# A two-layer mixer and MoE kernel: the last expert pair's rows combined on TensorE, and the pool projection walked by token tiles

### What does this kernel compute?

```python
for i in range(2):
    h = rmsnorm(x, g_mix[i])
    if i == 0:
        z = h @ w_in_mla[0]            # attention mixer
        mix = mla_mixer(...)
    else:
        z = h @ w_in_pool[0]           # 1024 -> 1024, "the pool projection"
        mix = multiscale_pool(z[..., :768], w_pool_mix[0], pool_scale[0])
    xa = memory_cross_attention(qc, mem_k, mem_v)
    x = x + jnp.concatenate([mix, xa], axis=-1) @ w_o[i]
    # 32 experts, each token takes 2 of them
    x = x + hierarchical_moe(rmsnorm(x, g_ffn[i]), ...)
return rmsnorm(x, g_final)
# hierarchical_moe: y = y + comb[:, e:e+1] * ((silu(t @ w_gate[e]) * (t @ w_up[e])) @ w_down[e])
```

### What does the change do?

- GpSimd scatters the rows of pairs 0 to 14 only. At the start 8 MB of zeros are written to both tables. During pair 15 ScalarE's queue asks for the table, and each `rows_in` tile is waited for by VectorE directly.
- Pair 15's rows stay in SBUF. The router also makes marks (token by slot) for the last pair, times the token's weight; TensorE turns them in pair 0, and after pair 15 it multiplies them by the pair's rows, 8 matmuls of 512 columns in float32, whose results VectorE adds to `X`.
- The pool projection goes tile by tile: each token tile is turned from unnormed `X`, split and projected, and the norm's factor is applied to the product. Its order on VectorE interleaves the table's rows, the last pair's rows, the low parts of the weights, and the splits.
- In the overflow branch, late rows are added separately (not taken with these inputs). Some semaphores are merged, and the pool weights come as two halves.

```diff
@@ block.sync
+            sp.wait_ge(sem("constants"), 4)
+            for l in range(2):
+                z = zeros.rearrange("p (a n) -> p a n", a=1).to_broadcast([P, 2 * NT, D])
+                sp.dma_start(y_dram[l].rearrange("(a p) n -> p a n", p=P), z).then_inc(sem("cleared"), 16)
...
-                sp.wait_ge(sem("moe_done"), l + 1)
-                for t in range(NT):
-                    for j in range(2):
-                        sp.dma_start(YL[t][:, j, :], y_dram[l][j * S + t * P:j * S + (t + 1) * P, :])\
-                            .then_inc(sem(f"rows_in_{t}"), 16)
                 if l == 0:
                     sp.wait_ge(sem("gu_full"), PAIRS)
+                    sp.wait_ge(sem("x_moe"), 1)
                     load_out(sp, 1)
-                    sp.wait_ge(sem("y_full"), PAIRS - 2)
+                    sp.wait_ge(sem("x_moe"), NT - 1)
@@ block.gpsimd
                 for i in range(PAIRS):
                     if i + 4 < PAIRS:
                         gather(i + 4)
-                    scatter(i)
+                    if i + 1 < PAIRS:
+                        scatter(i)
@@ block.scalar, experts
+                    if i == 0:
+                        act.wait_ge(sem("marks_T"), l + 1)
+                        act.activation(HOT, bank(3), ACT.Copy).then_inc(sem("marks_copied"), 1)
                     hidden_turned(i)
+                    if i == PAIRS - 1:
+                        for b in range(2):
+                            act.wait_ge(sem(f"scattered_{b}"), 16 * SCATTERED[b] * (l + 1))
+                        for t in range(NT):
+                            for j in range(2):
+                                act.dma_start(YL[l][t][:, j, :], y_dram[l][j * S + t * P:j * S + (t + 1) * P, :])\
+                                    .then_inc(sem(f"rows_in_{t}"), 16)
                     rows_out(i)
@@ block.scalar, behind the experts of layer 0 (norm_squares(3) now holds split(4..7), TOK_HI and projected(0))
-            for k in range(KD):
+            for k in range(KD // 2):
                 split(k)
             norm_squares(3)
-            norm_turned(3)
@@ block.vector, router: the marks of the last pair
+                dve.scalar_tensor_tensor(out=LM, in0=AB[:, :, e], scalar=-float(S), in1=bank(7, NT, E)[:, :, e],
+                                         op0=ALU.mult, op1=ALU.add)
+                link(dve.tensor_tensor(LW2, A12[:, :, e], wide(w, P, 2 * NT, PAIR), ALU.mult))
+                link(dve.tensor_tensor(LW, LW2[:, 0:NT, :], LW2[:, NT:, :], ALU.add))
+                link(dve.scalar_tensor_tensor(out=last, in0=s, scalar=-float(S), in1=m, op0=ALU.add, op1=ALU.is_equal))
+                dve.tensor_tensor(last, last, w, ALU.mult).then_inc(sem("marks"), 1)
@@ block.vector, behind the experts
+                def scattered_rows(t):
+                    dve.wait_ge(sem(f"rows_in_{t}"), 16 + 32 * (l + 1))
+                    for j in range(2):
+                        link(dve.scalar_tensor_tensor(out=X[:, t, :], in0=YL[l][t][:, j, :], scalar=wtok[:, j, t:t + 1],
+                                                      in1=X[:, t, :], op0=ALU.mult, op1=ALU.add))
+                def last_rows(t):
+                    for j in range(2):
+                        dve.wait_ge(sem("combined"), 2 * NT * l + 2 * t + j + 1)
+                        part = X[:, t, j * 512:(j + 1) * 512]
+                        ins = dve.tensor_tensor(part, bank(COMB_AT[t] + j), part, ALU.add)
+                    ins.then_inc(sem("x_moe"), 1)
                 if l == 0:
-                    for k in range(KD - 2):
-                        split(k, KD + k + 1, w_pool, POOL_LO)
-                for t in range(NT):
-                    (rows of the table for t, then norm_tile(2 * l + 3, t - 1))
-                norm_tile(2 * l + 3, NT - 1)
+                    low_parts(0, 2)
+                scattered_rows(0)
+                last_rows(0)
+                scattered_rows(1)
+                if l == 0:
+                    turned(0)
+                    last_rows(1)
+                    norm_tile(3, 0)
+                    low_parts(2, KD)
+                    turned(1)
+                    norm_tile(3, 1)
+                    for t in (2, 3):
+                        scattered_rows(t)
+                        last_rows(t)
+                else:
+                    last_rows(1)
+                    norm_tile(5, 0)
+                    for t in (2, 3):
+                        scattered_rows(t)
+                        last_rows(t)
+                        norm_tile(5, t - 1)
+                    norm_tile(5, NT - 1)
@@ block.tensor, experts
+                    if i == 0:
+                        pe.wait_ge(sem("marks"), 2 * l + 2)
+                        for t in range(NT):
+                            ins = pe.transpose(bank(3)[:, t * P:(t + 1) * P], LAST[:, t, :], ident[:, :])
+                        ins.then_inc(sem("marks_T"), 1)
...
+                for t in range(NT):
+                    for j in range(2):
+                        pe.matmul(bank(COMB_AT[t] + j), HOT[:, t * P:(t + 1) * P], YS[:, (PAIRS - 1) % 2, j * 512:(j + 1) * 512],
+                                  start=True, stop=True).then_inc(sem("combined"), 1)
@@ block.tensor, pool projection
-            norm_turned(3)
-            project([(TOK_HI, W_HI), (TOK_HI, POOL_LO), (TOK_LO, W_HI)], ...)
+            def pool_project(t):
+                pe.wait_ge(sem("tok_lo"), KD + 2 * t + 2)
+                if t < 2:
+                    pe.wait_ge(sem("x_moe"), t + 2)
+                elif t == 2:
+                    pe.wait_ge(sem("x_moe"), NT)
+                ...
+                for part in range(2):
+                    for j in range(2):
+                        for k in range(4 * part, 4 * part + 4):
+                            if t == 0 and j == 0:
+                                pe.wait_ge(sem("w_hi"), KD + k + 1)
+                            for tokens in (TOK_HI, TOK_LO):
+                                pe.matmul(bank(ZP_AT[t] + j), tokens[:, t, k, :], W_HI[:, k, j * 512:(j + 1) * 512], ...)
+                    if part == 0 and t + 1 < NT:
+                        turn_tokens(t + 1)
+                for j in range(2):
+                    for k in range(KD):
+                        if t == 0 and j == 0:
+                            pe.wait_ge(sem("w_lo"), KD + k + 1)
+                        ins = pe.matmul(bank(ZP_AT[t] + j), TOK_HI[:, t, k, :], POOL_LO[:, k, j * 512:(j + 1) * 512], ...)
+                    ins.then_inc(sem("zp_full"), 1)
+            turn_tokens(0)
+            for t in range(NT):
+                pool_project(t)
```

More of the change, by code:

```diff
@@ L221, in program @@
         ORDER = ((0, 1, 2), (1, 0, 2))
-        YL = [view(HT, 0, 2, D), view(HT, 2 * D, 2, D), view(T, 0, 2, D), view(T, 2 * D, 2, D)]
+        XNflat = XN[:, :, :].rearrange("p t n -> p (t n)")
+        YL = [[view(XNflat, 0, 2, D), view(WEflat, 2 * RB + KD * D, 2, D), view(WEflat, 2 * RB + KD * D + 2 * D, 2, D),
+               view(XNflat, 2 * D, 2, D)], [view(WIN, 2 * D * t, 2, D) for t in range(NT)]]
+        YX = [view(WEflat, 2 * D * t, 2, D) for t in range(NT)]
+        HOT = view(T, 4864, S)
+        zeros = view(T, 2816, D)
         gain = view(T, 4352, D)
@@ L242, in program @@
         FIRST_ROWS = view(T, 4096, D)
+        LAST = FIRST
+        LM = view(T, 2944, NT, PAIR)
+        LW2 = view(T, 2952, 2 * NT, PAIR)
+        LW = view(T, 2968, NT, PAIR)
         PM = view(T, 1600, 2 * NT, E)
@@ L468, in _ @@
             link(pool.memset(kr_tok, 0.0))
+            link(pool.memset(zeros, 0.0))
             pool.memset(stat[:, 48:49], 0.0).then_inc(sem("constants"), 1)
@@ L502, in _ @@
             kr = ZS[:, :, QR + KVR:ZA]
[L503 to L507, removed]
+            pool.tensor_copy(kr_tok[:, :, 0:ROPE], kr).then_inc(sem("wh_ready"), 1)
+            pool.tensor_copy(kr_tok[:, :, NOPE:NOPE + HALF], kr[:, :, HALF:]).then_inc(sem("wh_ready"), 1)
+            pool.tensor_copy(kr_tok[:, :, NOPE + HALF:QKD], kr[:, :, 0:HALF]).then_inc(sem("wh_ready"), 1)
+            pool.wait_ge(sem("w_qkv_in"), 48)
             for k in range(KQ):
@@ L526, in _ @@
                 g = GN[:, 3 + l, :].rearrange("p (k a) -> p k a", a=1)
-                pool.tensor_tensor(WR[:, l], WR[:, l], wide(g, P, KD, NR), ALU.mult).then_inc(sem("wr_ready"), 1)
+                pool.tensor_tensor(WR[:, l], WR[:, l], wide(g, P, KD, NR), ALU.mult).then_inc(sem("wh_ready"), 1)
             for k in range(KD):
@@ L575, in scatter @@
                     g, b = PAIRS * l + i, i % 2
+                    if i == 0:
+                        pool.wait_ge(sem("cleared"), 16 * 4)
                     pool.wait_ge(sem("ys_act"), g + 1)
@@ L593, in _ @@
                 with pool.If(rounds > 0):
-                    pool.wait_ge(sem("slot_cleared"), 16 * 2)
+                    pool.wait_ge(sem("cleared"), 16 * 4)
                     pool.wait_ge(sem("slot_pos_ready"), l + 1)
```

(106 more changed lines are left out.)

132 lines of the change are left out of this document (70 added, 62 removed).

### What does the profiler show before the change?

One profiled execution on the slowest core, in us unless ns is written; L12 is line 12 of the kernel. 1 busy time (PEld: TensorE's weight loads), 2 busy tenths in 40 slices (PEclk: granted clock), 3 DMA queues, 4 the chain that ended last, 5 costly groups with the idle time before them and its releaser, 6 DMA issues. The chain is left out here.

```text
span 949.4 us, 12000 instructions
## 1 busy us (share of the span) xinstructions
PE 782.4 (82%) x4884; PEld 513.5 (54%) x4884; DVE 308.7 (33%) x599; ACT 242.9 (26%) x534; POOL 138.7 (15%) x166
## 2 busy tenths in 40 slices
PE   4998989899999997777770798899899997777850
PEld 3676445578765554443430687488655553444420
DVE  4146676913521111101017814513521111111106
ACT  4245666602211111101015404502211111111102
POOL 4010010400121111110005400200121110100000
PEclk9999999999999999999995799999999999999995
DMA  9800000075799999999987300185799999999926
GB/s 330 288 1 1 0 1 1 1 287 223 280 361 419 419 419 420 420 419 421 421 362 286 107 1 1 37 369 215 310 342 421 419 421 419 419 420 421 413 110 260
DMA packets 53049, 258.29 MB, mean 272 GB/s; under 512 B 13922, under 2 KB 14978, under 8 KB 27904
## 3 DMA queue, kind: packets, MB, share of 16 engines
q1 hardware_dynamic: 43808, 241.18, 62.5%
q0 software_dynamic: 9184, 16.31, 4.9%
HBM read 250.51 MB, written 23.20 MB: 288 GB/s over the span
## 5 line engine op out<-in xcount | busy, mean ns | idle before, releaser
L1644 PE MATMUL bank<-WE,T 128*64 128x256 f32 x1408 | 158.4, 380 | 25.1 <-DMA WE<-in_w_expert_up_dram 12.5
L1644 PEld LDWEIGHTS bank<-WE,T 128*64 128x64 f32 x1408 | 105.2, 137 | 84.2 <-issue 24.5
L1195 DVE TENSOR_TENSOR T<-bank,T 128x256 f32<-128x256 f32 x32 | 13.6, 424 | 246.3 <-ACT T L864 246.2
L1657 PE MATMUL bank<-WE,T 128*64 128x512 f32 x352 | 80.4, 598 | 15.5 <-ACT T L871 13.7
L578 POOL DMA_INDIRECT expert_rows<-T,SIDX x32 | 32.1, 1003 | 394.3 <-DVE T L1202 394.3
L1644 PE MATMUL bank<-WIN,T 128*64 128x256 f32 x640 | 72.4, 381 | 17.1 <-DMA WIN<-in_w_expert_gate_dram 9.0
L864 ACT ACTIVATE T<-bank 128x256 f32<-128x256 f32 x32 | 12.3, 384 | 249.6 <-PE bank L1644 249.6
L1644 PEld LDWEIGHTS bank<-WIN,T 128*64 128x64 f32 x640 | 47.5, 137 | 45.6 <-issue 16.4
L1202 DVE COPY T<-bank 128x512 f32<-128x512 f32 x32 | 22.1, 691 | 137.7 <-PE bank L1657 137.7
L1657 PEld LDWEIGHTS bank<-WE,T 128*64 128x64 f32 x352 | 25.0, 136 | 55.7 <-issue 38.2
L878 ACT ACTIVATE T<-bank 128x512 f32<-128x512 f32 x32 | 19.1, 597 | 134.0 <-PE bank L1657 134.0
(11 more groups left out here) (290 smaller groups left out, 1228.8 us busy)
## 6 DMA issues: line engine op xcount, KB each, us to landing
WE<-in_w_expert_gate_dram SPq DMA_DIRECT2D x44, 1024.0 KB, 23.9
WE<-in_w_expert_up_dram SPq DMA_DIRECT2D x44, 1024.0 KB, 22.8
WE<-in_w_expert_down_dram SPq DMA_DIRECT2D x44, 1024.0 KB, 23.1
WIN<-in_w_expert_gate_dram SPq DMA_DIRECT2D x20, 1024.0 KB, 24.4
WIN<-in_w_expert_up_dram SPq DMA_DIRECT2D x20, 1024.0 KB, 23.1
XN<-in_w_expert_down_dram SPq DMA_DIRECT2D x20, 1024.0 KB, 22.8
WE<-in_w_o_dram SPq DMA_DIRECT2D x4, 2048.0 KB, 24.2
xn_rows<-HT SPq DMA_DIRECT2D x8, 512.0 KB, 2.8
```

Of the source, the lines that this page charges most:

```text
L1644: ins = pe.matmul(out_[half(e), :], XGT[:, b, k, half(e)], units[e][:, k * FE:(k + 1) * FE], start=(k == 0), stop=(k == KD - 1))
L1657: ins = pe.matmul(bank(6 + j)[half(e), :], AT[:, k, half(e)], units[e][:, k * D + j * 512:k * D + (j + 1) * 512], start=(k == 0), stop=(k ...
```

### How long did it take before?

| | |
|---|---|
| median of 3 runs | 951.87 us (950.51 to 953.2) |
| the profiled execution's own time, and its span | 951.11 us, 949.4 us |
| busy: TensorE (PE), VectorE (DVE), ScalarE (ACT), GpSimd (POOL) | 82%, 33%, 26%, 15% |
| mean granted TensorE clock | 0.964 of full speed |
| bytes moved | 258.29 MB, 272 GB/s over the span |

### Faster or slower?

Run time went down by 1.6%.

The changed kernel takes 936.78 us (median of 4 runs, 933.76 to 939.3) against 951.64 us before (also 4 runs); the ratio is 0.9841, with a 95% interval of 0.9809 to 0.9874. The profiled executions have spans of 934.8 and 949.4 us, 14.6 us apart.

The account below looks back on a forecast made before the run. Expert stages were taken as bound by the weight stream and hardly touched; behind pair 15 VectorE sets the pace. 951.9 - 10.5 (layer boundary) - 2 (end of layer 1) + 1.5 (marks) = 941 us, range 933 to 949.

Parts of the forecast that it names:

- the two places of the gain: Two stretches behind pair 15, TensorE idle and VectorE setting the pace: layer boundary 10.5 us less, end of layer 1 net 2.
- The layer boundary: Pair 15 of layer 0 to the pool projection's end: tiles start near 517 and 532, end near 567 not 577.6, 10.5 us less.
- What sets the start of tile 1: Pool projection: VectorE's new order, through the third tile's rows (another 4.0 us), releases tile 1 near 532 us.
- The end of layer 1: After pair 15: VectorE's 9.71 us wait for table rows nearly all goes, 2 may remain; 8 adds cost 5.5; net 2 less.
- The marks and the zeros: Router and pair 0, each layer: marks, four transposes and a copy cost 1.5 us for both layers; zeros travel in idle queues.
- The way to a slower kernel that I named: Pair 15: ScalarE's requests 5 us late per layer; projection largely at half clock, 10 us or more; near 956; slower 0.08.
- The sum: Whole kernel: 951.9 less 10.5 (boundary) and 2 (end of layer 1), plus 1.5 (marks), gives 941 us.

### Why the forecast of a gain held, and where its sizes were off

The time fell from 951.64 to 936.78 us; 941 was forecast, with 933 to 949 as the range. The direction and the two places of the gain were named rightly, the forecast gain of 10.9 us was too small by a quarter against 14.9.

- **The layer boundary, the main cause.** The forecast was that with the pool projection walked tile by tile, tile 0 starts near 517 us, tile 1 near 532, and the projection ends near 567, 10.5 us earlier. The trace shows 516.9, 531.85 and 566.6, in a kernel whose copy of pair 15 came 1.7 us later than before. Counted from VectorE's copy of pair 15 the stretch went from 80.4 to 67.3 us, 13.1 less (12.3 less in a second execution). That the tile order makes it is shown by taking it away: with all four tiles turned and split before the first matmul, and all else kept, the stretch took 88.7 us and the kernel 955.02 us. With pair 15 sent through the table again and the tile order kept, it took 68.0 us, as the changed kernel beside it did (68.1). The boundary's term was mis-sized, 10.5 us for 13.1. The end before was read 0.4 us early (577.6 is the start of the last matmul, which ends at 578.0). VectorE began the low parts of the weights 5.2 us after the copy and not 6.3 as before, which I had kept; in a second execution it was 6.2, so this 1.1 us is partly the luck of one execution. From there to the start of tile 1 it took 27.4 us and not 28.1. The last three tiles took 34.7 us, where 34 was forecast and 35 stood between the two times given (532 and 567).
- **What sets the start of tile 1.** I put it on VectorE's chain alone, and that step was wrong; that 532 us was met was in part luck. The start is set by a loop through three engines: TensorE turns tile 1 behind the first half of tile 0's products, ScalarE copies, VectorE splits and adds the rows of the third tile. From that turn to the start of tile 1 it took 8.5 us in both executions of the changed kernel, and in the three variants that kept the products for pair 15 and the tile order. In the profiled execution VectorE waited 1.1 us for ScalarE's copy in this loop, in a second execution not at all. Without two of the eight low parts VectorE had 2.4 us less to do, and the wait was 2.3 us; tile 1 started 31.7 us after the copy (32.6 and 33.4 in the changed kernel), where VectorE's chain alone would have given 30.0 to 30.6 (an estimate from the 2.4 us).
- **The end of layer 1.** Forecast: the wait for the table's rows, 9.7 us, nearly all saved but for 2 us, against 8 adds of 0.69; net 2 us. Measured: 27.2 to 24.1 us, 3.1 less. The wait that remains is 1.39 us and the adds take 10.3 us for 16, 0.645 each, 5.2 for eight: 9.71 - 1.39 - 5.2 = 3.1. With pair 15 through the table again this stretch was 28.0 us beside 24.0, and the kernel took 942.48 us beside 937.3. The mis-sized terms are the wait left (2 us for 1.39) and the adds (5.5 us for 5.2), and the difference of 2.2 us was rounded down to 2.
- **The marks and the zeros.** I charged 1.5 us for both layers. From the first gate product of pair 0 to its down product, 9.37 us became 9.81 in layer 0, and 9.38 became 9.81 in layer 1: 0.9 us in all. It does not show at the end of the experts: from the first gate product to the copy of pair 15 layer 0 took 231.4 us before and 231.5 after, and the whole stage up to the copy in layer 1 took 341.2 and 341.1 (342.9 in a second execution, so less than about 2 us could not be told there). The 8.4 MB of zeros travel between 45 and 67 us, where the queues had been idle, and the attention's first score matmul is at 100.5 us, 100.3 before.
- **The way to a slower kernel that I named** came in part, and hidden. ScalarE's eight requests took 6.8 us in layer 0, and its half of pair 15's copy came 3.55 us after VectorE's. With SyncE asking instead the two halves came together, but VectorE then waited 3.9 us for the rows, the boundary took 66.4 us and the kernel 937.09 us, as the changed one beside it (937.3). Until the rows landed there, the queues were full: DMA share 1.01 at 405 GB/s. The half clock came too, but not for most of the projection: it lasted 5.7 us at the start of tile 0, where the matmuls started 0.43 us apart instead of 0.23, so the 13 of that stretch lost some 2.6 us (an estimate). From 522.6 us on the granted clock was 1.00.
- **The sum.** By the traces: +1.7 - 13.1 - 0.1 - 3.1 = -14.6 us. Of the 1.7 us, for which the forecast had no term, 1.6 stand before the experts: the granted clock was 0.62 in 3.7 us before the first output projection, which began at 195.9 us and not at 194.3. In a second execution of the same kernel it was 1.00 there and the projection began at 194.3. Four of seven profiles of the changed kernel and its variants have this fall, the one profile of the kernel before has not. In the attention the change merges semaphores and adds a wait of VectorE for the zeros; whether it has a part in the fall is open.

Up to 1.6 us of the boundary's gain may come from a collision that is gone; this is argued from the traces and was not tested by itself. Before the change the last two low parts of the weights stood on VectorE behind the splits of all tokens, and one took 3.42 us beside a subtraction on GpSimd; TensorE waited 1.6 us for it. In the changed kernel all eight took 1.21 to 1.23 us. GpSimd was idle beside the last six; beside the first two it ran short operations, and there it was GpSimd's that grew (one of 0.25 us took 1.03). With two of them given to GpSimd one of VectorE's took 3.40 us, and nothing was won. The Trainium skill, in "SBUF — State Buffer", section "SBUF: two separate sides", says that the port pair which VectorE and GpSimd share is an exclusive lock, taken for a whole instruction also by a VectorE operation with two SBUF inputs when GpSimd's reads SBUF. The traces agree: 1.22 us with GpSimd idle, 3.40 beside GpSimd operations of 2.9 and 3.4 us.

Left open: what the half clock at the start of tile 0 costs in the end. No run kept TensorE busy there. In the profiled execution VectorE waited 1.1 us for the copy of the turn that stands behind those matmuls, and in a second execution not at all, so an estimate from these two waits is 1.1 us at most for the start of tile 1. Also open: how much of the rows' landing is due to the pool weights that travel with them, and what the smaller parts of the change did (the pool weights in two halves, the merged semaphores), which no run undid.

### What carries over to other kernels?

Where a product over all token tiles waits for a chain of another engine, walk it by tiles and interleave that chain; then read the new start of each tile from the engine that comes last in the loop, since work taken off one member may come back as its wait for another. An early request for data pays only up to the landing: compare the wait for the DMA with the wait for the engine that asks, before moving the request. Judge a two-part change by undoing each part; here undoing the one showed at the layer boundary only and undoing the other at the end of layer 1 only. And judge a theory by its steps: a number in its range can come about in another way.

### What did the runs show of the hardware that was not expected?

- Requests by ScalarE held up its arithmetic. Eight of 512 KB took 6.8 us in layer 0 beside the pool weights (0.35 to 1.44 us each) and 5.1 us in layer 1. The Trainium skill, "DMA: Bandwidth & Descriptors", section "Issuing engines are not separate DMA queues", says that asking from several engines saves only the time of the sequencer, usually small beside the DMA. The traces agree: a request took 0.33 to 1.49 us against a median of 7.7 us from request to landing (both layers), and moving the requests to SyncE changed the time by 0.2 us of 937. Eight in a row still came to 6.8 us, and ScalarE's copy of pair 15 stood behind them.
- VectorE beside GpSimd, in the profile of the kernel before:

```profile
L1019 DVE TENSOR_TENSOR w_pool_lo<-WE,weights_hi x8: 1211/1316/3422, 503.9 to 535.4; 128x1024 fp32r<-128x1024 f32 x8
```

and in its timeline:

```profile
534.31 4.55 DVE L1019 TENSOR_TENSOR w_pool_lo<-WE,weights_hi 128x1024 fp32r<-128x1024 f32 x2
...
534.56 11.31 POOL L631 TENSOR_TENSOR w_out_lo<-WE,w_out_hi 128x1024 fp32r<-128x1024 f32 x4 [15.62 <-ACT w_out_hi L721]
...
539.01 0.47 PE L1533 MATMUL bank<-weights_hi,tokens_hi 128*128 128x512 f32 x1 [1.58 <-DVE w_pool_lo L1019]
```

One of eight equal operations took 3.42 us, the median 1.32. It is one of the last two (4.55 us together), beside GpSimd's subtractions, and TensorE waited 1.58 us behind it. A mean would have hidden it.
